# Three raw and five prepared weight buffers, prepared four weights chunks ahead, in a two-block fp32 transformer kernel

## The edit

The raw ring goes from five slots to three (`NRAW`), the prepared ring from four slots to five (`NW`), and the preparation of a weights chunk is laid out four weights chunks ahead of its matmuls instead of three (`LOOK`). `NFIRST`, the slots of the first stages, follows from `NRAW`: nine in place of eleven. A raw slot is 4 KB on each partition and a prepared pair 8 KB, so the memory taken is the same. Every transfer and every instruction that computes stays.

```diff
@@ -140,9 +140,9 @@
 R_CW, R_CB, R_BA, R_BX, R_LAM = 0, 64, 80, 96, 112
 NR2 = 128
 BW = 96
-NRAW, NW = 5, 4
+NRAW, NW = 3, 5
 NFIRST = NRAW + 6
-LOOK = 3
+LOOK = 4
 MSCALE = float(192) ** -0.5
```

## The computation

```python
def first_block(...):
    mod = (c_act @ ada_w[l] + ada_b[l]).reshape(B, N_MOD, D)   # 2048 x 12288, one row of c
    h = rmsnorm(x, norm_mix_g[l]) * (1.0 + scale_m) + shift_m
    x = x + gate_m * token_mix(h, ...)          # h @ w_in (2048 x 11344), wo, wuq, wukv, w_out
    h = rmsnorm(x, norm_ffn_g[l]) * (1.0 + scale_f) + shift_f
    x = x + gate_f * swiglu(h, ...)             # (silu(g) * u) @ w_down, hidden 5632
...
def second_block(...):                          # for each of two layers
    proj = jnp.einsum('bsd,de->bse', h, w_in[l])                # 2048 x 6656
    ...
    y = jnp.einsum('bse,ed->bsd', mixed, w_out[l])
```

## Baseline

| | before |
|---|---|
| median of 3 runs | 2615.11 us (2612.5 to 2615.41) |
| profiled execution | 2616.49 us, its span 2614.7 us |
| TensorE matmul (PE) busy | 2546.4 us, 97% |
| VectorE (DVE) busy | 1697.4 us, 65% |
| ScalarE (ACT) busy | 1289.7 us, 49% |
| loaded | 555.73 MB, 213 GB/s in the mean |
| share of the chain that ended last | PE 87%, DVE 2%, ACT 1% |

### Its profile

One profiled execution on the slowest core, in us unless ns is written; L12 is line 12 of the kernel. 1 busy time (PEld: TensorE's weight loads), 2 busy tenths in 40 slices (PEclk: granted clock), 3 DMA queues, 4 the chain that ended last, 5 costly groups with the idle time before them and its releaser, 6 DMA issues.

```text
span 2614.7 us, 34013 instructions
## 1 busy us (share of the span) xinstructions
PE 2546.4 (97%) x12327; PEld 2142.6 (82%) x12327; DVE 1697.4 (65%) x2184; ACT 1289.7 (49%) x1824; POOL 62.2 (2%) x102
## 2 busy tenths in 40 slices
PE   3999999999999999999999999999999999999999
PEld 3798887888888887888888888889888988888887
DVE  6887876777776755676655454556667655676664
ACT  3544555434565445444443444445755545665543
POOL 0000000000000000000000000000000100010000
PEclk9999999999999999999999999999999999999999
DMA  9975665888677665788756666566665565655564
GB/s 362 387 257 184 197 194 190 303 294 268 222 225 230 201 214 169 249 265 267 242 188 193 194 190 189 184 186 187 183 183 163 155 206 155 183 182 177 147 202 134
DMA packets 279921, 555.73 MB, mean 213 GB/s; under 512 B 24287, under 2 KB 45101, under 8 KB 279117
## 3 DMA queue, kind: packets, MB, share of 16 engines
q1 hardware_dynamic: 274048, 541.79, 65.1%
q0 software_dynamic: 3040, 8.69, 1.0%
q10 hardware_dynamic: 2668, 3.09, 0.3%
HBM read 549.83 MB, written 2.10 MB: 211 GB/s over the span
## 4 chain that ended last, share of the span: by engine, by line
PE 87%; DVE 2%; ACT 1%; issue 1%; POOL 0%; DVEq 0%; ACTq 0%
PE gp L861 79%; PE tp L861 5%; PE tp L864 2%; DVE wlo L1919 0%; ACT whi L1300 0%; DVE xs L1919 0%; DVE stat L2244 0%; DVE yd L1919 0%; ACT sx L1300 0%; DVE rg L1925 0%; DVE sx L1919 0%; DVE sx L1922 0%; DVE st L1919 0%; ACT mxh L1300 0%; DVE stat L1922 0%
## 5 line engine op out<-in xcount | busy, mean ns | idle before, releaser
L1919 DVE TENSOR_TENSOR wlo<-raw,whi 128x1024 fp32r<-128x1024 f32 (+1 forms) x828 | 987.0, 1197 | 703.5 <-ACT whi L1300 700.7
L861 PE MATMUL gp<-whi,h 128*128 128x512 f32 (+1 forms) x4352 | 1368.4, 389 | 7.1 <-DVE h L1919 4.9
L1300 ACT ACTIVATE whi<-raw 128x1024 fp32r<-128x1024 f32 (+1 forms) x828 | 854.3, 1036 | 770.7 <-PE gp L861 705.9
L861 PEld LDWEIGHTS gp<-whi,h 128*128 128x128 f32 x4352 | 815.5, 188 | 160.8 <-issue 10.8
L861 PE MATMUL gp<-wlo,h 128*128 128x512 f32 (+1 forms) x2176 | 834.5, 384 | 0.0
L861 PEld LDWEIGHTS gp<-wlo,h 128*128 128x128 f32 x2176 | 410.0, 188 | 72.7 <-issue 1.2
L1925 DVE SCALAR_TENSOR_TENSOR acc<-raw,cact,acc 128x1024 f32<-128x1024 f32 x150 | 191.9, 1279 | 7.8 <-DMA raw<-in_ada_w_dram 6.7
L861 PE MATMUL gp<-whi,ah 128*128 128x512 f32 x352 | 138.0, 392 | 0.0
L861 PE MATMUL gp<-whi,al 128*128 128x512 f32 x352 | 137.1, 389 | 0.0
L861 PE MATMUL gp<-wlo,ah 128*128 128x512 f32 x352 | 137.0, 389 | 0.0
L861 PE MATMUL gp<-h,whi 128*128 128x256 f32 (+1 forms) x528 | 103.7, 294 | 8.5 <-DVE h L1919 4.9
(11 more groups left out here) (333 smaller groups left out, 2590.3 us busy)
## 6 DMA issues: line engine op xcount, KB each, us to landing
raw<-in_w_in_dram SPq DMA_DIRECT2D x306, 512.0 KB, 4.4
raw<-in_ffn_w_in_dram SPq DMA_DIRECT2D x176, 512.0 KB, 4.5
raw<-in_ada_w_dram SPq DMA_DIRECT2D x159, 512.0 KB, 4.8
raw<-in_w_out_dram SPq DMA_DIRECT2D x96, 512.0 KB, 4.4
raw<-in_ffn_w_down_dram SPq DMA_DIRECT2D x88, 512.0 KB, 4.3
raw<-in_w_in_dram SPq DMA_DIRECT2D x64, 384.0 KB, 3.5
raw_first<-in_ada_w_dram SPq DMA_DIRECT2D x33, 512.0 KB, 11.4
raw<-in_gla_wo_dram SPq DMA_DIRECT2D x32, 512.0 KB, 5.5
```

The costliest lines, as they stand in the source:

```text
L861: return e.matmul(o, l, r, start=start, stop=stop)
L1300: return e.activation(o, i, f, **kw)
L1919: return e.tensor_tensor(o, a, b, op)
```

## Expected

TensorE was taken to bound the kernel, with three raw slots turning too slowly where modulation chunks ride between weights. Terms +43, +15, +35 and +7 sum to +100 us, giving 2715 us, range 2660 to 2775.

## On the chip

The kernel now needs 4.0% more time.

| | before | after |
|---|---|---|
| median of 4 runs each | 2613.99 us (2612.5 to 2615.41) | 2719.95 us (2716.22 to 2725.03) |
| profiled execution | 2616.49 us | 2717.8 us |

The change makes the kernel slower: ratio 1.0403, 95% interval 1.0391 to 1.0415, or +106 us. The two profiled executions are 101.3 us apart, and what follows by stages adds up to that.

What follows compares the result with a forecast made beforehand.

Steps and rivals of the forecast that it cites:

- TensorE bounds the kernel, so a starved stretch is paid in full: Where the change acts, TensorE is busy for all of 450 to 605 us, so all lost time is on the path.
- The turn of a slot: landing, rounding and subtraction, 6.7 us, or one chunk per 2.25 us with three slots: Raw ring: 4.5 + 1.04 + 1.20 us for weights, about 6.1 for modulation; five slots allow a chunk every 1.3 us.
- Weights alone keep up at 2.7 us a chunk: Weights-only stretches: a chunk's twelve matmuls take TensorE about 2.7 us, so three slots at 2.25 us still suffice.
- The dense stage: +43: 450 to 605 us: 88 chunks, one per 1.75 us, need 198 us at 2.25 us each, against 155: +43 us.
- Latent attention: +15: 605 to 815 us: 93 chunks fit on average, but come unevenly, costing +15 us.
- First part of the feed-forward layer: +35: First feed-forward half: 32 modulation and some 75 weights chunks need 241 us against about 204: +35 us.
- Small losses: +7: At the start and around the scans, small losses add +7 us.
- More prepared slots absorb a burst, not a rate: Prepared ring: the added slots cannot make up for a raw ring that loads too slowly; no gain was put in the sum.
- The strongest way to another end: fewer in flight land sooner, the turn falls to 5.2 us: Raw ring: a chunk every 1.75 us and deeper lead give 2608 us; faster by over 0.2% got 3%, within 0.2% 3%.

## Review

### Why the prediction was right

The forecast was 2715 us (2660 to 2775), slower with 94%; the measured time is 2719.95 us against 2613.99. The main cause is that a raw slot (a load buffer) is held for about 6.8 us per chunk in the densest stage, 4.4 of them the transfer's way from issue to landing, so that three slots take in one 512 KB chunk per 2.28 us. The three stages in which many modulation chunks ride between the weights want more: before the change they took one chunk per 1.76 us (the dense stage, that of `gla_wo`), per 2.00 (the feed-forward layer, as far as modulation chunks ride in it) and per 2.19 (latent attention). TensorE starves there. It is shown twice: with three raw slots alone (and, as these fix it, nine slots for the first stages) the kernel took 2719.92 us, and with 112 of the modulation chunks left out the changed kernel took 2615.77 us, 9 us more than the kernel before without them. What makes these 9 us stayed open.

**TensorE bounds the kernel, so a starved stretch is paid in full.** Right. The span of the profiled execution grew by 101.3 us, and these three stages grew by 99 of them. Elsewhere only about 3 us were given back, in the stages of weights alone.

**The turn of a slot: landing, rounding and subtraction, 6.7 us, or one chunk per 2.25 us with three slots.** Right in the dense stage. Measured were 228 GB/s, and 88 chunks in 200.7 us, one per 2.28 us, a turn of 6.83 us. A weights chunk held its slot for 7.0 us, as the forecast had it. A modulation chunk held it for 6.5 us and not 6.1, since it lay landed for 0.83 us until VectorE came to it; the sum had no term for that. The landing was taken from a stretch of the kernel before where transfers follow one another slowly (4.5 us in the median), not from the dense one (5.5 us); with three slots the dense stage showed 4.5. That the two agree was argued and not known. With four raw slots it was 5.2, and there a turn of 7.5 us, so a turn measured with few in flight is too short for more slots: my later forecast for four raw slots alone (2618 us, measured 2630.55) failed by that.

**Weights alone keep up at 2.7 us a chunk.** Right. The rest of the feed-forward layer and block two, 1332.4 us before, took 1329.1 us after.

**The dense stage: +43.** Measured +46.2 (154.5 to 200.7 us). **Latent attention: +15.** Measured +22.3. The forecast said that its 93 chunks fit on average and put 15 us on their uneven order by estimate; the sign was right and the size was low by a third. Two things were off. The 93 came from bytes over 512 KB, but the stage has 96 transfers, 16 of them of 384 KB, and each takes a slot: at 2.25 us they need 216 us and do not fit the 210.6. And a turn took 7.27 us there and not 6.7, with 1.11 us in which a landed chunk was not yet read, though the landing was shorter (4.11 us). What makes a chunk wait there was not isolated. **First part of the feed-forward layer: +35.** Measured +30.5: the stretch with modulation chunks in it, 104 chunks, went from 207.8 to 236.3 us, one per 2.27 us. **Small losses: +7.** Measured about +2: +3.4 at the start, +2.1 around `mla_wo`, and about -3 in the stages of weights alone. The sum of +100 was right partly because these misses cancel.

**More prepared slots absorb a burst, not a rate.** Right, as far as three raw slots go: with four prepared slots and the shorter lead the kernel took 2719.92 us, with five and the longer lead 2719.95.

**The strongest way to another end: fewer in flight land sooner, the turn falls to 5.2 us.** It did not fall so far: it was 6.83 us. Landing fell from 5.5 to 4.5 us for `gla_wo`, and the 4.5 us of the sum already held that. The Trainium skill (DMA: Bandwidth & Descriptors, "Anatomy of one DMA") gives one transfer from the GpSimd path a fixed 2.0 us and bytes over 436 GB/s, an estimate of 3.2 us for 512 KB. The transfers here are issued by SyncE; with three slots the shortest of `gla_wo` took 3.4 us and the median 4.5, and the measurement decides.

**What the prediction did not say** is that TensorE's clock would fall. It was granted at 0.91 in the dense stage, with stretches at 1.2 GHz, the first long one from within the idle time of 492.1 to 502.2 us. In that stage it costs next to nothing of its own: with TensorE's use of the modulation sums put later, the stage ran at 0.97 and took 198.6 us in place of 200.7, and the kernel 2717.51 us in place of 2719.95, intervals overlapping. By the two clocks, an estimate, some 24 us less of the stage ran at 1.2 GHz, for 2.1 us of time. In the other two stages the clock did not change by it (0.96 to 0.97), so its price there is not shown. The Trainium skill (TensorE: Matmul & The Clock Gate, "HAM oscillation — how this bites in real kernels") tells of the same sequence, a wait for data and then a start at the low clock, and adds the low clock's time to the loss; the trace agrees on the sequence, and in the dense stage the ring's rate hid its price.

### What to carry to other kernels

A ring of load buffers has a rate, slots over turn. The turn here was mostly the time from issue to landing (4.4 of 6.8 us), and this is far more than the 1.75 us in which 512 KB pass at the 299 GB/s of the dense stage before. So read issue to landing, add the instructions that hold the slot and the time for which a landed chunk lies unread, divide by the slots, and compare it with the busiest stage's demand, not with the mean (213 GB/s over this kernel, 299 in its dense stage). Count transfers and not bytes: a smaller one takes a slot all the same. Buffers behind the converting step can't replace buffers ahead of it; a reserve covers a burst, and the 56 weights chunks of the dense stage (32 of `gla_wo` and 24 of `w_in` issued in it) are no burst. Count everything that rides in the ring: weights alone would have let three slots pass unnoticed.

When an engine starves, the wait at which it stands names what came last in its list, and here taking that wait away (10.1 us at its longest) mostly moved the time to the next one; the test is whether the supplier's rate changed.

### What the runs showed of the hardware

- Landing of a 512 KB transfer grew with the slots of the ring, at the same work: 4.5 us with three, 5.2 with four, 5.5 with five (medians of `gla_wo`; 4.38, 4.78 and 5.14 us in the mean of all 88 chunks of the stage). So slots bring less than in proportion: a chunk per 2.28 us with three, per 1.89 with four. DMA was busy for 0.72, 0.83 and 0.88 of the time from 454 to 605 us.
- TensorE ran stretches of the dense stage at 1.2 GHz and lost next to nothing by it, as its weights came too slowly for either clock level over the stage: 0.91 of full clock and 0.97 gave 200.7 and 198.6 us.
